# The order of token tiles in compressed, selected and window attention, turned in two of four head pairs

## The edit

Pairs 0 and 2 take their token tiles in the order 0 to 7; pairs 1 and 3 in the order 7 to 0, as all did before.

```diff
         CMP, SEL, WIN = 0, 1, 2
-        steps = [(i, t, kinds) for i in range(PAIRS) for t in reversed(range(NT)) for kinds in ((SEL,), (WIN, CMP))]
+        order = lambda i: range(NT) if i % 2 == 0 else reversed(range(NT))
+        steps = [(i, t, kinds) for i in range(PAIRS) for t in order(i) for kinds in ((SEL,), (WIN, CMP))]
         low = lambda t, kind: max(0, t - WIN_TILES + 1) if kind == WIN else 0
```

## What the kernel has to compute

```python
sc = jnp.einsum('bqhgd,bchd->bhgqc', qb, kc) * scale      # compressed keys
sc = jnp.where(dist_c >= 0, sc + bias_c, -jnp.inf)
pc = softmax(sc)
o_c = jnp.einsum('bhgqc,bchd->bqhgd', pc, vc)
...
ss = jnp.einsum('bqhgd,bhqkd->bhgqk', qb, ksel) * scale   # selected keys
ss = jnp.where((dist >= 0)[:, :, None], ss + bias_s, -jnp.inf)
ps = jax.nn.softmax(ss, axis=-1)
o_s = jnp.einsum('bhgqk,bhqkd->bqhgd', ps, vsel)
...
o_w, _ = banded_attention(q_n, ks_win, vs_win, NSA_WINDOW, tbl_n, 1)   # window of 512
o_nsa = gate_c * o_c + gate_s * o_s + gate_w * o_w
```

## The kernel as it stood

| what | value |
|---|---|
| time, median of 3 runs | 1806.18 us (1804.73 to 1806.97) |
| the profiled execution's own time | 1804.76 us |
| its span | 1803.0 us |
| mean granted TensorE clock | 0.974 |
| TensorE matmul busy | 1681.8 us, 93% |
| VectorE busy | 606.9 us, 34% |
| ScalarE busy | 415.8 us, 23% |
| first and last score matmul of the stage | 428.5 and 667.5 us |

### One profiled run, no edit

One profiled execution on the slowest core, in us unless ns is written; L12 is line 12 of the kernel. 1 busy time (PEld: TensorE's weight loads), 2 busy tenths in 40 slices (PEclk: granted clock), 3 DMA queues, 4 the chain that ended last, 5 costly groups with the idle time before them and its releaser, 6 DMA issues. The chain is left out here.

```text
span 1803.0 us, 37075 instructions
## 1 busy us (share of the span) xinstructions
PE 1681.8 (93%) x16013; PEld 1132.2 (63%) x16013; DVE 606.9 (34%) x1568; ACT 415.8 (23%) x933; POOL 178.5 (10%) x220
## 2 busy tenths in 40 slices
PE   6999999998999999899999989969999999999892
PEld 3444446997777777644444445547787788787682
DVE  3533331002666666566655322262010011110003
ACT  4000000003666656410100012112121222122122
POOL 1205000000111110000000000001111111111110
PEclk9999999999999999999999999979999999999996
DMA  9873223301001007324443182149999999999985
GB/s 335 258 225 109 88 75 120 98 36 41 29 16 43 31 4 240 122 82 125 134 126 90 25 312 96 59 159 392 346 396 399 396 394 401 400 391 391 390 312 206
DMA packets 155456, 355.74 MB, mean 197 GB/s; under 512 B 15519, under 2 KB 94999, under 8 KB 138875
## 3 DMA queue, kind: packets, MB, share of 16 engines
q1 hardware_dynamic: 128112, 303.14, 45.1%
q0 software_dynamic: 13456, 27.93, 5.8%
q10 hardware_dynamic: 13724, 22.27, 3.5%
HBM read 321.58 MB, written 47.13 MB: 204 GB/s over the span
## 5 line engine op out<-in xcount | busy, mean ns | idle before, releaser
L2412 PE MATMUL psum<-sb_m_xT,sb_m_ring 128*64 128x64 f32 (+1 forms) x4096 | 177.6, 244 | 2.3 <-issue 1.6
L2412 PEld LDWEIGHTS psum<-sb_m_xT,sb_m_ring 128*64 128x64 f32 x4096 | 169.1, 137 | 16.2 <-issue 13.0
L2331 DVE TENSOR_TENSOR sb_m_hT<-psum,sb_m_sg 128x128 f32<-128x128 f32 (+1 forms) x64 | 22.0, 345 | 339.2 <-ACT sb_m_sg L2193 339.2
L2412 PE MATMUL psum<-sb_m_xT,sb_front 128*64 128x64 f32 (+1 forms) x2560 | 110.5, 242 | 9.7 <-issue 4.9
L2193 ACT ACTIVATE sb_m_sg<-psum 128x128 f32<-128x128 f32 (+1 forms) x64 | 20.5, 320 | 423.7 <-PE psum L2412 423.7
L2412 PEld LDWEIGHTS psum<-sb_m_xT,sb_front 128*64 128x64 f32 x2560 | 103.7, 138 | 19.4 <-issue 17.5
L1702 PE MATMUL psum<-sb_w_o_sb,sb_mT 128*128 128x512 f32 x256 | 114.4, 601 | 0.0
L717 PE MATMUL psum<-sb_vD,sb_room 128*128 128x512 f32 x240 | 104.6, 592 | 0.0
L973 ACT ACTIVATE sb_d_probs<-sb_d_probs,sb_d_nmax 128x640 f32<-128x640 f32 (+7 forms) x128 | 93.3, 736 | 5.2 <-DVE sb_d_nmax L1013 4.6
L2180 ACT ACTIVATE sb_m_xT<-psum,sb_rowmod 128x64 f32<-128x64 f32 (+1 forms) x256 | 84.6, 436 | 40.7 <-PE psum L2400 40.7
L749 PE MATMUL psum<-sb_b_wvd,sb_rows 128*128 128x256 f32 x384 | 88.9, 393 | 0.0
(11 more groups left out here) (339 smaller groups left out, 2350.8 us busy)
## 6 DMA issues: line engine op xcount, KB each, us to landing
sb_m_ring<-in_exp_w_dram SPq DMA_DIRECT2D x48, 2048.0 KB
sb_front<-in_exp_w_dram SPq DMA_DIRECT2D x30, 2048.0 KB, 21.2
sb_rows<-in_exp_w_dram SPq DMA_DIRECT2D x18, 2048.0 KB, 24.9
sb_g_ada<-in_ada_w_dram SPq DMA_DIRECT2D x16, 1024.0 KB, 5.2
d_qk<-sb_n_b_sel ACTq DMA_DIRECT2D x20, 512.0 KB, 3.1
sb_front<-in_w_in_dram SPq DMA_DIRECT2D x16, 512.0 KB, 5.2
sb_front<-d_qk SPq DMA_DIRECT2D x15, 512.0 KB, 7.1
sb_n_b_sel<-in_w_in_dram SPq DMA_DIRECT2D x10, 512.0 KB, 8.2
```

The costliest lines, as they stand in the source:

```text
L2412: mm = pe.matmul(k.psum[part, c // 2, col:col + w], views[which][:, kk, c * P + CAPS * h:c * P + CAPS * (h + 1)], x[:, kk, 0:w], start=(kk ...
```

## A guess before measuring

The prediction took TensorE to bound the stage; seams between head pairs and the start gave -3.4 + 0.9 + 0.4 = -2.1 us, so 1804.1 us was forecast, with a range of 1800.5 to 1808.0 us.

## On the chip

New time over old: 0.9964, so close to no change.

The change makes the kernel faster: 1801.18 us (median of 16 runs, 1793.91 to 1804.73) against 1806.82 us (16 runs of before, 1803.27 to 1809.62). The ratio is 0.9964, with a 95% interval of 0.9955 to 0.9974, that is 4.7 to 8.1 us less.

The account below looks back on a forecast made before the run.

Parts of the forecast that it names:

- That TensorE is the limit, that only idle time moves, and that all of it lies on the path: In the stage from 436 to 672 us, TensorE was said to be the bound, with no work removed or added.
- That the eight-to-eight seams lose their wait: At the first and third seams, a wait of 1.7 us each was to go, 3.4 us saved.
- That the middle seam, one tile to one tile, comes out 0.9 us worse: Between second and third pairs: 1.7 us saved, about 2.6 us lost in the third pair's climb, net 0.9 us worse.
- That the upward start costs 0.4 us: At the stage's start, the upward order was to cost 4.8 us by estimate, against some 4.4 us before.
- The sum was -2.1 us: Over the whole stage: -3.4 + 0.9 + 0.4 = -2.1 us, a little over a tenth of a per cent.
- the range given: For the kernel's time: 1800.5 to 1808.0 us, around a forecast of 1804.1 us.
- the likeliest outcome, within 0.2%: For the kernel's time: a change of no more than 0.2% either way, given a chance of 0.57.
- The way to the slower side: In upward pairs' steps up to four tiles: each climb costs some 3 us more, about 1809 us; slower by over 0.2%: 0.12.

## Review

### Why the prediction was right and wrong

The main cause, as the runs show it: before, every head pair went from its eight-tile steps down to its one-tile steps, and the next pair began on an eight-tile step again. Such a place, where one pair ends and the next begins, is called a seam here; there are three. The next scores wait until VectorE has biased 2 x 1024 columns, about 2.5 us, and TensorE had only the transposes and products of one-tile steps to do; it missed 2.32, 2.06 and 2.06 us at the three seams. Two of these seams now run from eight tiles to eight, and there it misses nothing. The attention stage went from 246.20 to 240.81 us, and the kernel from 1806.82 to 1801.18 us. With only the first pair upwards the stage took 243.19 us, and the jumps left in it still waited 1.69 us each; with only the second pair upwards, the start untouched, it took 243.74 us.

Point by point:

- That TensorE is the limit, that only idle time moves, and that all of it lies on the path: right in the main. The 5.39 us that the stage lost appears in the kernel's medians (5.64 us). But busy time moved too: TensorE's idle time in the stage fell by 6.36 us and its busy time grew by 0.97 us, from 232.75 to 233.72 us. Of that, 0.56 us came in the first part, up to a late step of the second pair (538.00 us before, 537.55 us after), where the clock was low for longer, and 0.41 us in the rest, which holds the middle and third seams; what makes the second share is not shown. The split into busy and idle is the profile's, whose matmul ends are modelled.
- That the eight-to-eight seams lose their wait: right, with the size too small. It was put at 1.7 us a seam, the one long wait. The small steps before the jump wait as well, and 2.32 and 2.06 us went: 4.38 us in place of 3.4 us.
- That the middle seam, one tile to one tile, comes out 0.9 us worse: wrong, and this is the step that failed most. It was put together from 1.7 us saved and 2.6 us lost while the third pair climbs from one tile upwards: the first four steps were to start 2.13 us apart whatever TensorE has to do, and to hold 1.3, 1.6, 1.3 and 2.0 us of work. (These numbers give 8.5 - 6.2 = 2.3 us lost, not 2.6 us, so 0.6 us worse.) After the change the third pair's first steps start 1.64, 2.01, 1.90 and 2.57 us apart (549.82, 551.46, 553.47, 555.37, 557.94 us), 8.12 us in all, and hold 1.56, 1.72, 1.74 and 2.15 us of work, 7.15 us in all: 0.97 us was lost. So the spacing was 0.4 us too long and no constant, and the work was 0.95 us too small. Nor was 2.13 us a fixed latency before: 1.92 us of it was TensorE's own work. The whole seam misses 1.34 us in place of 2.06 us. By the stage's length it gains only about 0.3 us, as the busy time named above takes back 0.4 us: 5.39 us less 3.01 us (the first pair alone upwards, where that pair took the same 52.67 us) leaves 2.38 us for the middle and third seams, of which the third makes 2.06 us.
- That the upward start costs 0.4 us: wrong in sign. With the first pair alone upwards the stage lost 3.01 us, 0.7 us more than the first seam's 2.32 us. The low clock did last longer, 0.50 (1.2 GHz, against 2.4 GHz at 1.00) in 432 to 440 us and 0.80 in 440 to 444 us, where before it was 0.57, 0.89 and 0.68 from 428 to 440 us, and that goes with the 0.56 us of added busy time. But the long wait of 2.80 us became two of 0.93 and 0.62 us, so 1.25 us of idle time went. The size hangs on the clock: with the first three pairs upwards, where the granted clock was 0.93 from 436 to 440 us in place of 0.50, the same first pair took 1.1 us less.
- The sum was -2.1 us, and the stage measured -5.4 us (the kernel -5.6 us): seams -4.4, start -0.7 and middle -0.3 us, in place of -3.4, +0.4 and +0.9 us. Each of the three terms missed by about 1 us, all to the same side. The time lies inside the range given, near its fast end, because the range was wide and not because the terms were right; the likeliest outcome, within 0.2%, did not come.
- The way to the slower side, that upward pairs lose in all steps up to four tiles, some 3 us a climb: refuted. (Two climbs of 3 us on top of the forecast would also make 1810 us, not 1809 us.) With the first three pairs upwards, two of them entered straight from an eight-tile step, the stage took 239.69 us, and no wait at a seam was over 0.49 us.

On the clock, the rows of the changed kernel show it at 0.50 in 432 to 440 us, behind the 3.08 us in which TensorE stood still between the stages, and back at 1.00 from 444 us on. The Trainium skill, "TensorE: Matmul & The Clock Gate", Part 1, says that "the default state is throttled, and activity releases the throttle"; the trace agrees.

### What to carry to other kernels

In a pipeline that works on step s, s-1 and s-2 at once, what a step's slow pass hides behind is the work of the steps before it. Order steps of unequal size so that size does not jump up: a jump from one tile to eight left TensorE idle for 2.06 to 2.32 us here, a jump from eight to one for 0.65 and 0.89 us, one tile to one tile for 1.34 us, and eight to eight not at all. A spacing read off one order is no latency: before it is used as the price of another order, it has to be split into the engine's own work and its waits. And a loss that is worked out as a spacing less some work is a small difference of two larger numbers: here the two were off by 5% and 13%, and the loss came out as 2.6 us where 0.97 us was measured.

### What was not expected of the hardware

- Two executions can differ by as much as a change gives. The first profiles of the kernel before and after have spans of 1803.0 and 1802.9 us although a stage in the second is 5.39 us shorter; the stretch behind that stage, with the same code, measured 1127.0 to 1131.0 us over six traces. The stage itself repeated to 0.1 us (240.81 and 240.90 us).
- The same first pair, with the same instructions, took 52.67 us in one trace (the change) and 51.58 us in another (first three pairs upwards); the granted clock from 436 to 440 us was 0.50 in the first and 0.93 in the second.
